# Gated linear attention with two heads alternating in the row halves of the PE array, and the new tokens' v spread from split rows

**Profile.** How to read it: one execution, slowest core, us unless ns; L and a number is a source line. 1 busy time by engine, 2 the same in 40 slices (tenths; PEclk the granted TensorE clock), 3 DMA queues, 4 the chain that set the end, 5 groups by cost and what they waited for, 6 DMA issues and landing times.

```text
span 1483.7 us, 27886 instructions
## 1 busy us (share of the span) xinstructions
PE 1453.6 (98%) x11689; PEld 1425.4 (96%) x11689; DVE 731.5 (49%) x867; ACT 474.8 (32%) x547; POOL 209.6 (14%) x209
## 2 busy tenths in 40 slices
PE   6999999999999999999999999989999999999997
PEld 6989999999999999999999999979999999999997
DVE  6564544444443333476585774875344444443223
ACT  3432332322222221245264362553222222221111
POOL 6011130000000111113014040142210000000221
PEclk9999899999999999999999999999999999999998
DMA  6212122222222222646254263443222222212221
GB/s 238 86 58 97 38 106 86 85 85 98 100 76 78 78 97 96 236 139 224 86 197 165 91 243 111 152 165 123 95 91 85 85 93 105 85 67 81 96 97 59
DMA packets 32230, 165.84 MB, mean 112 GB/s; under 512 B 3904, under 2 KB 6224, under 8 KB 20400
## 3 DMA queue, kind: packets, MB, share of 16 engines
q1 hardware_dynamic: 21792, 126.90, 24.2%
q0 software_dynamic: 10384, 38.16, 7.2%
HBM read 140.46 MB, written 24.59 MB: 111 GB/s over the span
## 4 chain that ended last, share of the span: by engine, by line
PE 96%; DVE 2%; ACT 1%; POOL 0%; issue 0%; DMA 0%; DVEq 0%; SPq 0%; ACTq 0%
PE ps L1363 84%; PE ax L1722 2%; PE ax L1731 1%; PE ax L1704 1%; PE ax L1651 1%; PE ps L1861 1%; PE ax L1381 1%; DVE h_lo L713 1%; PE ax L1743 0%; PE ax L1689 0%; PE ax L1530 0%; PE ax L1388 0%; DMA x<-in_x 0%; DVE wlo L708 0%; PE ps L1436 0%
## 5 line engine op out<-in xcount | busy, mean ns | idle before, releaser
L1363 PE MATMUL ps<-h_hi,whi 128*128 128x260 f32 x2432 | 496.2, 285 | 1.4 <-DVE wlo L733 1.3
L1363 PE MATMUL ps<-h_hi,wlo 128*128 128x260 f32 x2432 | 492.2, 284 | 0.0
L1363 PE MATMUL ps<-h_lo,whi 128*128 128x260 f32 x2432 | 491.1, 284 | 0.0
L1363 PEld LDWEIGHTS ps<-h_hi,whi 128*128 128x128 f32 x2432 | 378.5, 190 | 5.8 <-issue 2.1
L1363 PEld LDWEIGHTS ps<-h_hi,wlo 128*128 128x128 f32 x2432 | 377.1, 189 | 0.0
L1363 PEld LDWEIGHTS ps<-h_lo,whi 128*128 128x128 f32 x2432 | 376.2, 189 | 0.0
L353 ACT ACTIVATE whi<-raw 128x2048 fp32r<-128x2048 f32 (+1 forms) x119 | 210.7, 1770 | 489.9 <-PE ps L1363 482.1
L708 DVE TENSOR_TENSOR wlo<-raw,whi 128x2048 fp32r<-128x2048 f32 (+1 forms) x119 | 255.5, 2147 | 128.5 <-ACT whi L353 128.3
L724 DVE TENSOR_TENSOR t<-ps,rstd 128x520 f32<-128x520 f32 x108 | 75.3, 697 | 273.7 <-PE ps L1363 268.9
L1363 PE MATMUL ps<-hid_hi,whi 128*128 128x260 f32 x660 | 133.2, 283 | 0.0
L1363 PE MATMUL ps<-hid_hi,wlo 128*128 128x260 f32 x660 | 132.7, 282 | 0.0
(11 more groups left out here) (260 smaller groups left out, 1579.8 us busy)
## 6 DMA issues: line engine op xcount, KB each, us to landing
raw<-in_w_f SPq DMA_DIRECT2D x44, 1024.0 KB, 4.8
raw<-in_w_oi SPq DMA_DIRECT2D x24, 1024.0 KB, 4.8
raw<-in_w_d SPq DMA_DIRECT2D x32, 704.0 KB, 4.0
sring<-in_ret_in POOLq DMA_DIRECT2D x32, 512.0 KB, 4.8
out_ret_s<-sring POOLq DMA_DIRECT2D x32, 512.0 KB, 3.0
raw<-in_w_e SPq DMA_DIRECT2D x8, 1024.0 KB, 4.8
raw<-in_w_oo SPq DMA_DIRECT2D x8, 1024.0 KB, 4.8
raw<-in_w_eo SPq DMA_DIRECT2D x4, 1024.0 KB, 4.8
```

The lines of the kernel that those rows point to most:

```text
L1363: ins = pe.matmul(dst[t], lhs(a, kw), rhs[b][:, kx, HT * t:HT * t + HT], start=(first and n == 0 and q == 0), stop=(last and n == len(ks_) ...
```

**Old kernel.**

| | before |
|---|---|
| time, median of 3 runs | 1485.17 us (1481.28 to 1486.37) |
| profiled execution: time | 1485.23 us |
| profiled execution: span | 1483.7 us |
| PE busy | 1453.6 us (98%) |
| DVE busy | 731.5 us (49%) |
| ACT busy | 474.8 us (32%) |
| POOL (GpSimd) busy | 209.6 us (14%) |
| mean granted PE clock | 0.991 of full speed |

**Reference program.**

```python
# layer 0; c = CHUNK = 64
proj = rms_norm(x) @ w_in                 # q, k, v, g, a (16 wide), u (pooling)
log_a = log_sigmoid(a @ w_gate_b + b_gate) / 16
for each chunk:                           # per head
    b = cumsum(log_a)
    qe, ke = q * exp(b), k * exp(-b)
    att = where(mask, qe @ ke.T, 0)
    o = qe @ S + att @ v
    S = exp(b_last) * S + (k * exp(b_last - b)).T @ v
# a new token of each of 8 sequences:  S = exp(log_a) * S + k.T v ;  o = q S
o = rms_norm(o, gla_gain) * silu(g)
p = (trailing_mean(u, window) - u) @ pool_w * pool_scale
x = x + concat(o, p) @ w_out
x = x + (silu(h @ w_gate) * (h @ w_up)) @ w_down     # then layer 1, then a final norm
```

**Modification.**

- In the attention products and in the products of q with the chunk states, two heads that lie on partitions 0 to 63 and 64 to 127 take turns, instead of one head after the other. The output products wait once for all masked attention tiles and for the taken output of the new tokens, and all `att` products come before the state products.
- The new tokens' v is written as a high part on rows 0 to 7 and 64 to 71 and a low part on rows 32 to 39 and 96 to 103 of a zeroed tile `evs`. A selector `esel` turns the spread into 8 fp32r matmuls over all 128 rows, where there were 16 fp32 ones over 8 rows and 64 columns. GpSimd zeroes both tiles, ACT fills the selector, and DVE does two more small subtractions.
- The gate tile `a` holds its high columns and its low columns side by side in one weight tile, and has two passes instead of three; the following product with `w_gate_b`, tiled twice, adds both.
- On ACT, `pool_hi(0)` comes ahead of both copies of the turned k instead of between them.

```diff
@@ -136,12 +136,12 @@
...
     wa_raw, o2 = region("wa_raw", [P, KT * P], F32, o)
-    evs, _ = region("evs", [NS, 512], F32, o)
+    evs, o3 = region("evs", [P, 256], F32R, o)
+    esel, _ = region("esel", [P, NS, P], F32R, o3 + 1024)
     wa_hi, o = region("wa_hi", [P, KT * P], F32R, o2)
-    wa_lo, o = region("wa_lo", [P, KT * P], F32R, o)
     reset, o = region("reset", [P, NP_], F32, o)
-    wgb, o = region("wgb", [16, 256], F32, o)
-    a16, o = region("a16", [16, T], F32, o)
+    wgb, o = region("wgb", [P, 256], F32, o)
+    a16, o = region("a16", [P, T], F32, o)
     assert o <= end
@@ -219,6 +219,7 @@
...
             "gla_kv_turned", "gla_kv_taken", "gla_v_spread", "gla_dec_state", "gla_chunk_kv", "gla_states")]
+        s_evz, s_esel, s_evl = sem("gla_dec_v_zeroed"), sem("gla_dec_v_rows"), sem("gla_dec_v_lo")
         s_o, s_oc, s_od, s_odc, s_osq = [sem(n) for n in (
@@ -267,6 +268,10 @@
...
+        def dec_v(r):
+
+            return ax[2][0:NS, :].rearrange("p (i r n) -> p i r n", i=2, r=2)[:, :, r, :]
+
         def want(eng, s, v):
@@ -406,6 +411,11 @@
...
             e_hi(4)
+            act.wait_ge(s_evz, 2)
+            for r in range(2):
+                half = slice(CH * r, CH * r + CH)
+                a = act.activation(esel[half, :, half], ones[half, 8:16].unsqueeze(2).to_broadcast([CH, NS, CH]), ACT.Copy)
+            a.then_inc(s_esel, 1)
@@ -420,14 +430,16 @@
...
                 act.activation(att[:, q].rearrange("p b n -> p (b n)"), ax[q][:], ACT.Copy).then_inc(s_atc, 1)
+            pool_hi(0)
             for q in range(2):
...
                                ACT.Copy).then_inc(s_ktc, 1)
-                if q == 0:
-                    pool_hi(0)
             act.wait_ge(s_kt, 3)
-            act.activation(evs[:], ax[2][0:NS, :], ACT.Copy).then_inc(s_ktc, 1)
+            act.wait_ge(s_evz, 1)
+            for r in range(2):
+                a = act.activation(evs[CH * r:CH * r + NS, :].rearrange("p (i n) -> p i n", i=2), dec_v(r), ACT.Copy)
+            a.then_inc(s_ktc, 1)
             pool_hi(1)
@@ -725,7 +737,8 @@
...
             dve.wait_ge(s_wah, 1)
-            dve.tensor_tensor(wa_lo[:], wa_raw[:], wa_hi[:].bitcast(F32), ALU.subtract).then_inc(s_wal, 1)
+            wa_raw_, wa_hi_ = [t[:].rearrange("p (k n) -> p k n", n=P)[:, :, 16:32] for t in (wa_raw, wa_hi)]
+            dve.tensor_tensor(wa_hi_, wa_raw_, wa_hi_.bitcast(F32), ALU.subtract).then_inc(s_wal, 1)
             dve.wait_ge(s_vec, 16)
@@ -756,7 +769,7 @@
...
             for t in range(2):
-                a = dve.tensor_tensor(a16[:, HT * t:HT * t + HT], ax[t][0:16, 0:HT], rstd[0:16, HT * t:HT * t + HT], ALU.mult)
+                a = dve.tensor_tensor(a16[:, HT * t:HT * t + HT], ax[t][:, 0:HT], rstd[:, HT * t:HT * t + HT], ALU.mult)
             a.then_inc(s_out, 1)
@@ -861,6 +874,11 @@
...
             e_take("u2", two(tmp[0]))
+            dve.wait_ge(s_ktc, 3)
+            for r in range(2):
+                hi_, lo_ = [evs[a:a + NS, :].rearrange("p (i n) -> p i n", i=2) for a in (CH * r, CH * r + 32)]
+                a = dve.tensor_tensor(lo_, dec_v(r), hi_.bitcast(F32), ALU.subtract)
+            a.then_inc(s_evl, 1)
             pool_group(2)
@@ -1242,6 +1260,9 @@
...
+            pool.wait_ge(s_mm, E_AT["a"] + 1)
+            pool.memset(evs[:].bitcast(F32), 0.0).then_inc(s_evz, 1)
+            pool.memset(esel[:].bitcast(F32), 0.0).then_inc(s_evz, 1)
             for q in range(HEADS):
@@ -1349,7 +1370,8 @@
...
         def _(pe):
-            def product(m, par, ks_, lhs, rhs, first, last, before=None, after=None, count=True, banks=None, free=None):
+            def product(m, par, ks_, lhs, rhs, first, last, before=None, after=None, count=True, banks=None, free=None,
+                        passes=((0, 0), (0, 1), (1, 0))):
@@ -1358,10 +1380,11 @@
...
                         before(kx)
-                    for q, (a, b) in enumerate(((0, 0), (0, 1), (1, 0))):
+                    for q, (a, b) in enumerate(passes):
                         for t in range(2):
                             ins = pe.matmul(dst[t], lhs(a, kw), rhs[b][:, kx, HT * t:HT * t + HT],
-                                            start=(first and n == 0 and q == 0), stop=(last and n == len(ks_) - 1 and q == 2))
+                                            start=(first and n == 0 and q == 0),
+                                            stop=(last and n == len(ks_) - 1 and q == len(passes) - 1))
                     if after:
@@ -1409,12 +1432,12 @@
...
             def wa(a, k):
-                return (wa_hi, wa_lo)[a][:, k * P:k * P + P]
+                return wa_hi[:, k * P:k * P + P]
...
                 if name == "a":
-                    product(m, m % 2, KS, wa, h, True, True, before=h_ready(0), banks=[ax[t][:, 0:HT] for t in range(2)])
+                    product(m, m % 2, KS, wa, h, True, True, passes=((0, 0), (0, 1)), before=h_ready(0), banks=[ax[t][:, 0:HT] for t in range(2)])
                 elif name[0] == "z":
@@ -1466,13 +1489,15 @@
...
                 pe.wait_ge(s_ke, 1)
-                for q in range(HEADS):
-                    pe.wait_ge(s_vtc, q + 1)
-                    r = 64 * (q % 2)
+                for i in range(2):
+                    pe.wait_ge(s_vtc, 2 * i + 2)
                     for b in range(BLK):
-                        ins = pe.matmul(ax[q][:, P * b:P * b + P], ke[r:r + 64, q // 2, P * b:P * b + P],
-                                        eq[r:r + 64, q // 2, P * b:P * b + P], start=True, stop=True)
-                    ins.then_inc(s_at, 1)
+                        for q in (2 * i, 2 * i + 1):
+                            r = 64 * (q % 2)
+                            ins = pe.matmul(ax[q][:, P * b:P * b + P], ke[r:r + 64, i, P * b:P * b + P],
+                                            eq[r:r + 64, i, P * b:P * b + P], start=True, stop=True)
+                            if b == BLK - 1:
+                                ins.then_inc(s_at, 1)
@@ -1490,14 +1515,13 @@
...
-                pe.wait_ge(s_ktc, 3)
+                pe.wait_ge(s_evl, 1)
                 pe.wait_ge(s_atc, 4)
                 pe.wait_ge(s_gsd, 1)
+                pe.wait_ge(s_esel, 1)
                 for b in range(NS):
-                    for r in range(2):
-                        v = evs[:].rearrange("p (i r n) -> p i r n", i=2, r=2)[:, :, r, :]
-                        ins = pe.matmul(ax[b // 2][64 * r:64 * r + 64, 256 * (b % 2):256 * (b % 2) + 256],
-                                        ident[0:NS, b:b + 1].to_broadcast([NS, 64]), v, start=True, stop=True)
+                    ins = pe.matmul(ax[b // 2][:, 256 * (b % 2):256 * (b % 2) + 256], esel[:, b, :], evs[:], start=True,
+                                    stop=True)
                     if b % 2:
@@ -1518,19 +1542,21 @@
...
                 pe.wait_ge(s_st, 2 * NCH)
+                pe.wait_ge(s_am, 2 * HEADS)
+                pe.wait_ge(s_odc, 1)
                 for q in range(HEADS):
-                    pe.wait_ge(s_am, 2 * q + 2)
-                    if q == 3:
-                        pe.wait_ge(s_odc, 1)
-                    r = 64 * (q % 2)
                     for b in range(BLK):
...
                                   start=(b == 0), stop=False, skip_group_check=True)
+                for i in range(2):
                     for c in range(1, NCH):
-                        ins = pe.matmul(ax[q][:, CH * c:CH * c + CH], states[r:r + 64, q // 2, c - 1, :],
-                                        eq[r:r + 64, q // 2, CH * c:CH * c + CH], start=False, stop=(c == NCH - 1),
-                                        skip_group_check=True)
-                    ins.then_inc(s_o, 1)
+                        for q in (2 * i, 2 * i + 1):
+                            r = 64 * (q % 2)
+                            ins = pe.matmul(ax[q][:, CH * c:CH * c + CH], states[r:r + 64, i, c - 1, :],
+                                            eq[r:r + 64, i, CH * c:CH * c + CH], start=False, stop=(c == NCH - 1),
+                                            skip_group_check=True)
+                            if c == NCH - 1:
+                                ins.then_inc(s_o, 1)
@@ -1903,7 +1929,7 @@
...
                 ones=np.concatenate([np.full((P, 1), 1.0 / DM), np.ones((P, 7)),
-                                     (np.arange(P)[:, None] % 32 == np.arange(8)) & (np.arange(P)[:, None] < 64)],
+                                     (np.arange(P)[:, None] % 32 == np.arange(8)) & (np.arange(P)[:, None] < P)],
                                     axis=1).astype(f))
@@ -1927,13 +1953,13 @@
...
                             tiles(v["pool_scale"][0]), tiles(v["b_gate"][0]), c["kscale"], c["gm"]], axis=1),
-        w_a=np.pad(we[:, 1536:1552], ((0, 0), (0, P - 16))).reshape(KT, P, P).transpose(1, 0, 2).reshape(P, KT * P),
+        w_a=np.pad(np.tile(we[:, 1536:1552], (1, 2)), ((0, 0), (0, P - 32))).reshape(KT, P, P).transpose(1, 0, 2).reshape(P, KT * P),
```

(2 more changed lines are left out.)

**Outcome.** About level: a run takes 0.45% less time than it did.

| | before | after |
|---|---|---|
| median | 1482.6 us, 10 runs (1481.28 to 1486.55) | 1478.85 us, 10 runs (1472.13 to 1479.96) |
| mean of these runs | 1483.4 us | 1477.2 us |
| ratio, 95% interval | | 0.9955 (0.9941 to 0.9970) |
| profiled execution: time, span | 1485.23, 1483.7 us | 1479.96, 1478.4 us |
| mean granted PE clock | 0.991 | 0.991 |

The kernel became faster by 0.45%, 6.7 us of 1483 by the ratio. The medians lie only 3.75 us apart, because the runs of the changed kernel scatter over 8 us and most lie at the upper end; the means lie 6.2 us apart. Beside two of the experiments (the order of the products alone, the third pass) one execution of the kernel before was slow, 2037.62 us at a granted clock of 0.649, and the ratios leave it out.

What follows compares the result with a forecast made beforehand. PE, busy almost without a gap in layer 0's mixer, was taken as the bound, DVE before the chunk products; 4.2 and 2.7 us made 6.9 us, plus 1 us of clock; forecast 1477.5 us, range 1472 to 1483.

Steps and rivals of the forecast that it cites:

- State and attention products: halved steps: Layer 0 mixer: alternating array halves halves the step; state products give 3.4 us, attention products up to 1 us.
- The early wait for the new tokens' output: Head of the output products: they wait for the copy of the new tokens' output, costing about 0.7 us.
- PE's idle before p1: Before the second pooling tile: 1.19 us of PE idle from a late low part mostly goes with pool_hi(0) ahead.
- The spread of the new tokens' v: Layer 0 mixer: 3.4 us of PE become about 1 us; about 4.2 us gained up to chunk products, rest waits.
- the half clock in g0: First clock dip, at 112 us: lies inside the stretch bounded by DVE; no gain counted from it.
- The third pass of the gate tile: Gate tile at layer 0's start: dropping the pass gains nothing, since PE waits for DVE there.
- The fear behind it: Kernel start: less PE work in the gate tile may lengthen a slow stretch; reason for counting only 1 us of clock.
- Granted clock: 1 us more: Half-clock dip at 148 us: if it shrinks, up to 3 us more come; 1 us counted on average.
- The sum: End of output products: 4.2 us up to the chunk products with 2.7 us from the output products makes 6.9 us.

**Why the prediction held in the sum, and where its steps did not.**

1477.5 us were forecast for the change, 0.5% less than 1485.17; the ratio measured is 0.9955 (0.9941 to 0.9970), medians 1482.6 and 1478.85 us. The main cause of the measured gain is the order of the products of 64 rows: two such instructions overlap on TensorE when they lie in different halves of its rows (0.06 us from one to the next), and hardly when they lie in the same one (0.11 us). With that order alone in the old kernel the time fell by a ratio of 0.9968 (4.7 us). With the turns taken within one row half, all else of the change in place, the two groups of instructions took 4.2 us more at full clock and the kernel 1485.65 us; the gain was gone, in part because those runs also had a lower clock. ScalarE's copy moved ahead gave 0.9984 alone, 2.4 us. The two add to 7.1 us, against 6.7 for the whole change, so nothing is left for the other parts that the times, uncertain by about 2 us each, could show.

**State and attention products: halved steps.** Held. The 56 instructions of q with the chunk states went from 0.12 us apart to 0.06 us (6.8 us in all to 3.3; forecast 3.4 us less, measured 3.5), the attention products from 2.7 to 2.0 us (forecast up to 1 us). With turns between the same row halves of different output banks the state instructions were 0.11 us apart: alternating banks do next to nothing. The Trainium skill, page "TensorE: Matmul & The Clock Gate", section "The mechanism", says that a weight load overlaps with matmuls in flight only when the row group differs; the traces agree, with 0.06 against 0.11 us. A gain that the forecast missed: the att products of 128 rows, now in one block, take 3.7 us at full clock instead of four times 1.07. In the profiled run half clock took it back, with 5.3 us.

**The early wait for the new tokens' output: 0.7 us.** Right in kind, 0.44 us in size.

**PE's idle before p1, the second pooling tile: 1.2 us.** Held: that stretch became 1.36 us shorter, and moving ScalarE's copy alone took the idle away.

**The spread of the new tokens' v: 2.4 us less PE work, about 4.2 us gained up to the chunk products of k and v, the rest a PE wait.** The work was nearly as said: from its start to the next tile the spread went from 3.6 us (the forecast read 3.4) to 0.95. The wait was not. The forecast's terms up to there add to 4.6 us, which leaves 0.4 us of waiting beside the 4.2; measured were 1.82 us. It took the half clock in g0, the tile ahead of the chunk products, as hidden by VectorE. After the change g0 ran at full clock, PE came there earlier by that too, and waited for VectorE, which makes a low part of a weight chunk first, itself behind ScalarE's high part, and ends the new states at 112.4 us. The chunk products started 5.3 us earlier (4.6 counted from the attention products), and then ran at half clock and took 3.8 us instead of 2.5, so 4.0 us were left at their end. The forecast did not ask where the next half-clock stretch would lie: it lay behind the wait, on work that nothing hides. With the states updated first on VectorE the wait was gone, the chunk products took 2.6 us, and the pooling tile behind the output products, p3, came 3.4 us earlier. With the old spread put back the kernel took 1477.19 us: the new spread is worth about 1 us in the trace up to p3, and in the time nothing that can be told from zero.

**The third pass of the gate tile, the first product of layer 0, is worth nothing.** Held for PE's work: with three passes the next tile, q0, started at 21.6 us, with two at 21.8. The fear behind it, a longer slow stretch at the start, came true: in all four traces with two passes the pairs of matmuls took 0.64 us or more throughout the gate tile, in all four with three they quickened to 0.40 us inside it. What it cost is open; with the third pass put back the kernel took 1475.16 us, and the intervals overlap.

**Granted clock: 1 us more.** Not in the profiled pair. From 110 to 160 us of the span the clock took 6.9 us before and 6.8 us after, and one more stretch at half clock near 990 us took 1.7 us. That is most of why 7.3 us gained at the mixer's end (165.50 to 158.18 us) were 5.3 us at the kernel's end. Over many runs it fits: the mean clock was 0.9923 in ten runs of the changed kernel and 0.9915 in 25 of the kernel before, which makes 1.2 us as an estimate.

**The sum.** The forecast had 6.9 us at the end of the output products, and with the clock 7.9 us, 0.2 more than its 7.7. In the profiled pair that end came 5.75 us earlier, of which 0.7 us lay ahead of everything that the two kernels do differently in the attention; counted from the attention products it is 5.0 us. That the kernel's time came within 1 us of the forecast by the ratio, 6.7 against 7.7, is in part luck. In the profiled pair half clock cost 1.3 us in the chunk products and 1.6 us in the att products, which the forecast did not count, and 0.7 us ahead of the attention products and 1.6 us behind the output products came free, which it did not count either.

**What to carry to other kernels.**

Where a product uses half of the array's rows, let two that lie in different row halves take turns, instruction by instruction; this needs no new data layout here, only a loop turned inside out. The two also wrote different output banks here; turns between the halves within one bank were not run. Before counting a shorter stage of a busy engine, look which other engine's result comes next and when: 2.6 us of PE work taken out of the spread ended mostly in a wait of 1.8 us and in half clock behind it, and reordering two VectorE jobs took both away. Where single executions differ by several us through the clock, cut the trace at fixed instructions and compare the stretches, with the granted clock beside them.

**What the runs showed of the hardware.**

Granted clock and time go together from run to run of one and the same kernel. The ten runs of the changed kernel: 1472.13 and 1472.28 us at a mean clock of 0.996, 1474.86 us at 0.994, the other seven 1477.2 to 1480.0 us at 0.990 to 0.993. Of one of the half-clock stretches the eight traces show what comes before it. In the three where PE waited 1.8 us ahead of the chunk products of k and v, these ran at half clock in part (3.9 to 4.2 us); in the five without that wait they ran at full clock (2.6 us). Others lie at different places in like code. Tile g0 had one, with PE busy before and in it, in three of the four traces with the old spread of v, and in none with the new one; the att products had one in three of the six traces with these in one block, all six with the same wait of 0.44 us before them. One profile shows one such outcome only.

Turns within one row half were slower than one head after the other for the attention products (3.4 against 2.7 us for 32 instructions) and faster for the products of q with the states (6.1 against 6.8 us for 56), all at full clock. The reason was not isolated.

At the start the profile gives the clock as 1.00 while a pair of 260-column matmuls takes 0.64 us (9 to 24 us in the changed kernel) and not 0.40 us as later. In the kernel before, the same 0.64 us stand at 22 to 24 us beside a recorded clock of 0.50. So the durations, not that column, tell the speed there.
